# Expert gate and up weights: one 8 KB run per partition instead of two of 4 KB

### Which function is being tuned?

```python
def expert_choice_ffn(h, p):
    bsz, seq, dm = h.shape
    t = h.reshape(bsz * seq, dm)
    n_tok = t.shape[0]
    cap = EC_CAPACITY * n_tok // N_EXPERTS
    aff = jax.nn.softmax((t @ p["router_w"]).astype(jnp.float32), axis=-1)
    gate, idx = lax.top_k(aff.T, cap)
    xs = t[idx]
    hid = jax.nn.silu(jnp.einsum("ecd,edf->ecf", xs, p["exp_w_gate"])) * jnp.einsum("ecd,edf->ecf", xs, p["exp_w_up"])
    out = jnp.einsum("ecf,efd->ecd", hid, p["exp_w_down"]) * gate[..., None].astype(t.dtype)
    y = jnp.zeros_like(t).at[idx.reshape(-1)].add(out.reshape(-1, dm).astype(t.dtype))
    return y.reshape(bsz, seq, dm)
```

### What was edited?

A partition gets rows 2p and 2p + 1 of the 256 of a gate or up block, one run of 8 KB. The first half of a buffer then belongs to the even rows and the second to the odd ones, so a pick takes every second column of 256 token columns, and the gain and the shift have to be in that order too: eight matmuls with every second column of the identity and one copy put them into a new tile `paired`, in `project_out`. The down weights stay as they were.

```diff
         with ExitStack() as ffn:
...
+            late = dict(paired=sb(ffn, "paired", [P, 2, KC, 2]), gates=sb(ffn, "gates", [P, D // 2]), ...
...
 def expert_rows(I):
-    wide = [I[n].rearrange("l e (q c p) n -> p (l e q) c n", p=P, c=2) for n in ("exp_w_gate", "exp_w_up")]
+    wide = [I[n].rearrange("l e (q p c) n -> p (l e q) (c n)", p=P, c=2) for n in ("exp_w_gate", "exp_w_up")]
...
 def project_out(...):
             for n in range(EARLY):
-                sp.dma_start(early_slots(w_early, cst)[n].rearrange("p (c n) -> p c n", c=2), block(0, n)).then_inc(S("early_loaded"), 16)
+                sp.dma_start(early_slots(w_early, cst)[n], block(0, n)).then_inc(S("early_loaded"), 16)
...
                 if n == TAIL + 1:
                     pe.wait_ge(S("router"), 1)
                     pe.wait_ge(S("gates"), 2)
+                    for j, src in enumerate((gain[:, 1], modT[:, 3 * KC:4 * KC, :])):
+                        for c in range(2):
+                            chosen = C("ident").rearrange("p (m c) -> p c m", c=2)[:, c]
+                            for half in range(2):
+                                cols = ps[7][64 * half:64 * half + 64, 64 + 2 * KC * j:64 + 2 * KC * (j + 1)].rearrange("p (q c a) -> p c q a", c=2, a=2)[:, c]
+                                pe.matmul(cols, chosen,
+                                          src.rearrange("p (q h) a -> p h q a", h=2)[:, half], start=True, stop=True)
...
                 if n == TAIL + 2:
                     dve.wait_ge(S("shift_in"), 1)
+                    V.tensor_copy(paired[:].rearrange("p j k a -> p (j k a)"), ps[7][:, 64:64 + 4 * KC])
...
 def experts(...):
-                    dst = w[g % RING].rearrange("p (c n) -> p c n", c=2) if n < UPS or e == LAST else w[g % RING]
+                    dst = w[g % RING].rearrange("p (c n) -> p c n", c=2) if n >= UPS and e == LAST else w[g % RING]
...
-                    pe.matmul(ps[bank + k % 2][:, 0:PACK * CAPC], xtok0(k), ohc[...], start=True, stop=True).then_inc(S("pick_c"), 1)
+                    pe.matmul(ps[bank + k % 2][:, 0:PACK * CAPC], tokens(0, k), ohc[...], start=True, stop=True).then_inc(S("pick_c"), 1)
                     for t in range(2):
-                        mm = pe.matmul(ps[2 + k % 2][:, 0:PACK * CAPS], xtok[:, 1 + t, k * P:(k + 1) * P],
+                        mm = pe.matmul(ps[2 + k % 2][:, 0:PACK * CAPS], tokens(1 + t, k),
                                        ohs[...], start=(t == 0), stop=(t == 1))
...
-            def xtok0(k):
-                return xtok[:, 0, k * P:(k + 1) * P]
+            def tokens(t, k):
+                return xtok[:, t, (k // 2) * 2 * P:(k // 2 + 1) * 2 * P].rearrange("p (m c) -> p c m", c=2)[:, k % 2]
...
-                                         bias=modT[:, 3 * KC + k, 0:1], scale=gain[:, 1, k, 0:1]).then_inc(S("picked_s"), 1)
+                                         bias=paired[:, 1, k, 0:1], scale=paired[:, 0, k, 0:1]).then_inc(S("picked_s"), 1)
...
-                                    ..., gain[:, 1, k, 1:2], modT[:, 3 * KC + k, 1:2],
+                                    ..., paired[:, 0, k, 1:2], paired[:, 1, k, 1:2],
```

More of the change, by code:

```diff
@@ L167, in program @@
             w_early = sb(ffn, "w_early", [P, EARLY - 1, 2048])
-            late = dict(gates=sb(ffn, "gates", [P, D // 2]), gfin=sb(ffn, "gfin", [P, D]), shifts=sb(ffn, "shifts", [P, 48]),
+            late = dict(paired=sb(ffn, "paired", [P, 2, KC, 2]), gates=sb(ffn, "gates", [P, D // 2]), gfin=sb(ffn, "gfin", [P, D]), shifts=sb(ffn, "shifts", [P, 48]),
                         w_early=w_early, acc=acc, sums=acc[:, 0:T], xtok=xtok)
@@ L1775, in expert_rows, with project_out @@
     return block
-def project_out(nc, I, O, table, S, sb, ps, cst, par, modT, gain, xT, C, mixed, gates, gfin, w_early, acc, sums, shifts, xtok):
+def project_out(nc, I, O, table, S, sb, ps, cst, par, modT, gain, xT, C, mixed, paired, gates, gfin, w_early, acc, sums, shifts, xtok):
     RING, BANKS = 4, 3
@@ L1920, with experts @@
 PACK = 4
-def experts(nc, I, O, table, S, sb, ps, cst, par, modT, gain, xT, C, arena, gates, gfin, w_early, acc, sums, shifts, xtok):
+def experts(nc, I, O, table, S, sb, ps, cst, par, modT, gain, xT, C, arena, paired, gates, gfin, w_early, acc, sums, shifts, xtok):
     HOME = 2 * KC * T // 2048
@@ L2029, in pick @@
                         pe.wait_ge(S("picked_s"), i - 1)
-                    pe.matmul(ps[bank + k % 2][:, 0:PACK * CAPC], xtok0(k), ohc[:, PACK * g:PACK * (g + 1)].rearrange("p e c -> p (e c)"), start=True, stop=True).then_inc(S("pick_c"), 1)
+                    pe.matmul(ps[bank + k % 2][:, 0:PACK * CAPC], tokens(0, k), ohc[:, PACK * g:PACK * (g + 1)].rearrange("p e c -> p (e c)"), start=True, stop=True).then_inc(S("pick_c"), 1)
                     for t in range(2):
-                        mm = pe.matmul(ps[2 + k % 2][:, 0:PACK * CAPS], xtok[:, 1 + t, k * P:(k + 1) * P],
+                        mm = pe.matmul(ps[2 + k % 2][:, 0:PACK * CAPS], tokens(1 + t, k),
                                        ohs[:, t, PACK * g:PACK * (g + 1)].rearrange("p e c -> p (e c)"), start=(t == 0), stop=(t == 1))
                     mm.then_inc(S("pick_s"), 1)
-            def xtok0(k):
-                return xtok[:, 0, k * P:(k + 1) * P]
+            def tokens(t, k):
+                return xtok[:, t, (k // 2) * 2 * P:(k // 2 + 1) * 2 * P].rearrange("p (m c) -> p c m", c=2)[:, k % 2]
             def scatter(e, i):
@@ L2258, in pick @@
                     V.tensor_scalar(picked[:, k, 0:PACK * SLOTS].rearrange("p (e s) -> p e s", s=SLOTS)[:, :, 0:CAPC],
-                                    ps[(0 if g else 4) + k % 2][:, 0:PACK * CAPC].rearrange("p (e c) -> p e c", e=PACK), gain[:, 1, k, 1:2], modT[:, 3 * KC + k, 1:2],
+                                    ps[(0 if g else 4) + k % 2][:, 0:PACK * CAPC].rearrange("p (e c) -> p e c", e=PACK), paired[:, 0, k, 1:2], paired[:, 1, k, 1:2],
                                     ALU.mult, ALU.add).then_inc(S("picked_c"), 1)
```

### What does the profiler show before the change?

The page is one execution under the profiler, slowest core; times in us unless marked ns, Lnnn a source line. Parts: engine busy times, 40 slices in busy tenths (PEclk is TensorE's granted clock), DMA queues, the critical chain, the costliest instruction groups (busy, mean ns, idle before and its releaser), DMA issues. The chain is left out here.

```text
span 2297.1 us, 38484 instructions
## 1 busy us (share of the span) xinstructions
PE 2112.5 (92%) x16477; PEld 1072.9 (47%) x16477; DVE 835.5 (36%) x1832; ACT 402.2 (18%) x809; POOL 158.0 (7%) x188
## 2 busy tenths in 40 slices
PE   6799999999999999999999799989988999899886
PEld 2355455456666666666666543233322432243222
DVE  2234444535566666656431212222222221222113
ACT  2122222212332233222111110001000100010002
POOL 0000111101111101101101000000000000000000
PEclk9999999999999999999999899999999999999998
DMA  9965999932211121111225499999999999999996
GB/s 384 355 190 186 327 346 351 325 79 62 52 48 44 43 53 50 44 42 43 64 69 152 177 379 414 415 415 415 415 415 415 415 414 414 415 414 415 414 415 262
DMA packets 271345, 594.00 MB, mean 259 GB/s; under 512 B 24893, under 2 KB 165463, under 8 KB 251095
## 3 DMA queue, kind: packets, MB, share of 16 engines
q1 hardware_dynamic: 253783, 524.61, 61.1%
q0 software_dynamic: 17408, 67.11, 7.6%
HBM read 586.86 MB, written 4.82 MB: 258 GB/s over the span
## 5 line engine op out<-in xcount | busy, mean ns | idle before, releaser
L2075 PE MATMUL bank<-arena,picked 128*64 128x512 f32 x928 | 257.4, 610 | 23.3 <-DMA arena<-exp_w_up 19.7
L1231 PE MATMUL bank<-arena,w_rkv 128*128 128x384 f32 x736 | 271.7, 502 | 4.4 <-ACT raw_rkv L1468 4.4
L2277 DVE TENSOR_TENSOR x_sum<-x_sum,bank 128x512 f32<-128x512 f32 x180 | 115.5, 684 | 324.4 <-PE bank L2055 324.4
L2075 PE MATMUL bank<-w_early,picked 128*64 128x512 f32 x640 | 180.6, 605 | 12.2 <-DMA w_early<-exp_w_up 10.6
L1231 PEld LDWEIGHTS bank<-arena,w_rkv 128*128 128x128 f32 x736 | 130.1, 189 | 89.7 <-issue 17.4
L832 PE MATMUL bank<-arena,w_xz 128*128 128x384 f32 x448 | 155.0, 494 | 2.5 <-DMA w_xz<-w_in 2.5
L2075 PEld LDWEIGHTS bank<-arena,picked 128*64 128x64 f32 x928 | 78.2, 139 | 162.8 <-issue 162.4
L2164 ACT COPY gu<-bank 112x512 f32<-112x512 f32 x32 | 17.2, 589 | 657.4 <-PE bank L2075 657.4
L2075 PE MATMUL bank<-w_exp,picked 128*64 128x512 f32 x328 | 114.3, 608 | 10.0 <-DMA w_early<-exp_w_up 5.0
L1203 POOL TENSOR_TENSOR WI<-WX,cst 128x384 f32<-128x384 f32 x80 | 81.0, 1028 | 588.1 <-DVE WX L1673 384.4
L832 PEld LDWEIGHTS bank<-arena,w_xz 128*128 128x128 f32 x448 | 81.7, 190 | 80.1 <-issue 28.5
(11 more groups left out here) (434 smaller groups left out, 2892.6 us busy)
## 6 DMA issues: line engine op xcount, KB each, us to landing
w_ada<-w_ada POOLq DMA_DIRECT2D x64, 1024.0 KB, 8.4
arena<-exp_w_down SPq DMA_DIRECT2D x60, 1024.0 KB, 18.8
arena<-exp_w_up SPq DMA_DIRECT2D x58, 1024.0 KB, 18.5
arena<-exp_w_gate SPq DMA_DIRECT2D x58, 1024.0 KB, 18.7
w_early<-exp_w_up SPq DMA_DIRECT2D x41, 1024.0 KB, 18.6
w_early<-exp_w_down SPq DMA_DIRECT2D x40, 1024.0 KB, 19.3
w_early<-exp_w_gate SPq DMA_DIRECT2D x39, 1024.0 KB, 18.8
w_ada<-w_ada SPq DMA_DIRECT2D x32, 1024.0 KB, 11.4
```

Source lines behind the costliest of these rows:

```text
L1231: mm = pe.matmul(ps[feed_bank(i)][:, 0:T], spare[:, n] if first else w[:, m % 3, n % 8], hT[:, n % KC], start=(n % KC == 0), stop=(n % KC ...
L2075: mm = pe.matmul(ps[b][COLS[j], :], picked[:, k, at:at + 64], halves[j][:, c * 1024 + b * 512:c * 1024 + (b + 1) * 512], start=(k == 0), s ...
L2277: V.tensor_tensor(y, y if e else x, ps[(LAST_BANKS[i // 2 % 3] if e == LAST else 6) + i % 2][:], ALU.add).then_inc(S("added"), 1)
```

### What were the times without the change?

| | |
|---|---|
| time, median of 3 runs | 2297.72 us (2294.72 to 2304.19) |
| profiled execution, its span | 2297.1 us |
| PE busy in the span | 2112.5 us (92%) |
| DVE, ACT, POOL busy | 835.5, 402.2, 158.0 us |
| moved by DMA | 594.00 MB |
| chain that ended last: PE, DMA | 22%, 19% of the span |
| 1380 to 2297 us: packets under 8 KB, of all | 67369 of 81741 |
| 1380 to 2297 us: PE at L2075 waited for exp_w_up in `arena`, `w_early`, `w_exp` | 24.9, 15.7, 7.1 us |
| 1380 to 2297 us: SyncE's queue waited for PE at L2075, at L2099 | 256.4, 118.4 us |
| small matmul of `project_out`, L1863, two columns, x32 | median 184 ns |

### Faster or slower?

The kernel now needs 0.62% less time.

| | |
|---|---|
| time after, median of 4 runs | 2283.64 us (2282.29 to 2285.35) |
| ratio to the kernel before, 95% interval | 0.9938 [0.9925, 0.9950] |
| profiled execution, its span | 2283.2 us (before 2297.1) |
| packets of the whole execution | 238577 (before 271345), the same 594.00 MB |

What follows compares the result with a forecast made beforehand. The DMA stream of expert weights was taken to set the pace, with PE close behind. 2297.7 us less 16 for faster gate and up plus 3 of added cost gave about 2285, set at 2284 us, range 2274 to 2294.

Steps and rivals of the forecast that it cites:

- the sum: Whole kernel: 2297.7 - 16 + 3, about 2285 us; set at 2284 since the stream's first stretch may also gain.
- The DMA bounds the expert phase: Expert phase: DMA never idle, share 1.01 to 1.03; PE, busy 55.76 of 60 us, waits and could follow a faster stream.
- The rate follows the length of a run: Expert weight stream: gate and up, at 411 GB/s in 4 KB runs, would reach down's 422 in 8 KB runs.
- the mixture: Rival, expert stream: 422 GB/s belongs to mixture or down matrix, about 2301 us; within 0.5% had 0.35, slower 0.05.
- The size of the gain: Expert phase: an expert's gate and up take 39.8 instead of 40.8 us, 1.05 us less; about 16 us in all.
- 15 of 16 experts: Expert phase: count of experts that gain, as PE and its start pace the first ring of blocks.
- The cost: Before and at the start of the expert stream: 2 us for added matmuls and copy, 1 us for strided picks.
- The other side: Gate and up stay at 411 GB/s, added work and slower picks remain: about 2301 us; within 0.5% 0.35, slower 0.05.

### Why was the prediction right?

The main cause of the outcome: a run of 8 KB moves faster than two of 4 KB, and the stream of expert weights sets the pace. Gate and up, two thirds of an expert's 25.2 MB, went from 411 to 422 GB/s. The change was forecast at 2284 us and measured at 2283.64, 0.9938 of the time before. The mechanism and the size of the gain came out as forecast. That the time was hit to half a us is luck: runs of one kernel lie several us apart (before: 2294.72 to 2304.19), and the price of the added work, 3 us in the sum, is less than 1 us in the traces.

**The DMA bounds the expert phase.** Said because the DMA engines' share was 1.02 to 1.03 in the stretches shown (the forecast wrote 1.01 to 1.03), while PE was busy 55.76 of 60 us. Right: after the change PE was busy 57.09 of the 60 us and the stream still never paused, 420 to 423 GB/s in each slice of 57 us from 1370 us almost to the end. PE's waits for exp_w_up blocks shrank from 47.7 us to 34.2:

```profile
PE bank L2084 <- DMA arena<-exp_w_up: 17.6, 17, 3.1
PE bank L2084 <- DMA w_early<-exp_w_up: 11.1, 12, 3.1
...
PE bank L2084 <- DMA w_exp<-exp_w_up: 5.5, 6, 3.1
```

(the kernel after, from 1380 us on: us in total, times, longest).

**The rate follows the length of a run.** This was the step that the whole forecast stood on: in the kernel before, the stretch in which the down weights landed (runs of 8 KB) moved 422 GB/s, those of gate and up (4 KB) 411. It could have been the matrix, the mixture or the order of addresses. Three runs exclude these. With the changed rows in the same partitions, but loaded as two runs of 4 KB (each a DMA of its own, the other two runs have one per block), gate and up fell back to 411 to 412 GB/s and the time to 1.0006 of the kernel before. With down loaded in runs of 4 KB its stretch fell to 410 while gate and up kept 422 (2292.82 us, 0.9965). With gate and up in runs of 2 KB they moved at 387 (2336.72 us, 1.0152).

The three rates lie close to one line. On one of 16 engines 8 KB take 310.6 ns as one run (8192 B at 422/16 GB/s), 318.9 as two at 411, 338.7 as four at 387. That is 8.3 ns for the second run and 9.9 for each of the next two, where 1 GB/s of rounding is about 0.8 ns: some 8 to 10 ns for each run (packet), whatever its length. Taken off the 310.6 ns, they leave 301 to 303 ns for the bytes, or 433 to 436 GB/s. Where on the way from memory to SBUF the 8 to 10 ns arise, no run shows.

The Trainium skill ("DMA: Bandwidth & Descriptors", "Where 436 GB/s comes from") states a ceiling of 435.2 GB/s for the ports into SBUF; what is left of the line without packets agrees with that. The same page of the Trainium skill ("Why small descriptors are slow (HBM only)") names a fixed cost of about 3 cycles per packet, which at the 850 MHz that the page gives for the fabric is an estimate of 3.5 ns; the runs here show 8 to 10 ns, and the measurement decides.

**The size of the gain.** Forecast: 1.05 us per expert, 15 of 16 experts, 16 us. The chain of waits shows 4.2 and 4.1 us for four experts each, 1.04 per expert. From its first block to the first store the stream became 17.1 us shorter, 1 us more than the sum. Up to expert 1, where PE paces much of the stream, 0.8 us were gained. Over all 251 gate and up blocks that are loaded in this phase (263 MB) the two rates give 16.7 us, and 1 GB/s in one rate is 1.5 us; so the rates are known too roughly to tell whether 15 was the right count of experts. With the loads changed alone the stream became 16.0 us shorter.

**The cost.** Forecast: 3 us, 2 for the added matmuls and 1 for the strided picks. In the trace after, the 16 passes take 0.8 us (start, us, what):

```profile
1208.39 0.42 PE L1867 MATMUL bank<-gain,cst 128*64 128x16 f32 x8
1208.65 0.40 PE L1867 MATMUL bank<-modT,cst 128*64 128x16 f32 x8
```

So they were oversized; and the forecast's own 16 passes at 0.18 us make 2.9 us and not the 2 that it wrote. The picks became 5 ns longer per matmul (328 to 333 and 302 to 307 ns), 0.5 us for the first pack's 96.

The stream began 3.2 us later all the same, and the traces tell what that is made of. `project_out` itself began 0.9 us later, ahead of anything that was changed. The rest can be measured from its first matmul with left-over weights (the first of the two times in a row) to the first block of the stream. That is 115.0 us in the kernel before (1186.3 to 1301.33) and 117.4 after (1187.2 to 1304.57):

```profile
L1851 PE MATMUL bank<-arena x6: 486/486/590, 1186.3 to 1190.9; 128*128 128x384 f32 x6
...
L1851 PE MATMUL bank<-arena x6: 486/486/590, 1187.2 to 1191.9; 128*128 128x384 f32 x6
```

With the loads changed alone, without the added matmuls, it is 116.8 us:

```profile
L1851 PE MATMUL bank<-arena x6: 486/486/590, 1185.3 to 1189.9; 128*128 128x384 f32 x6
...
1302.08 0.33 SPq L1985 DMA_DIRECT2D arena<-exp_w_up  x1
```

In the other profiled run without them (the kernel before with gate and up in runs of 2 KB) it is 116.7, and in the four others with them 117.2 to 117.3. So the added work costs 0.4 to 0.7 us. The other 1.7 to 1.8 us come from a stretch at a lower clock: in the kernel after 0.92 from 1206 to 1212 us and 0.79 from 1212 to 1218, a loss of (0.08 + 0.21) x 6 = 1.7 us; with the loads alone 0.77 from 1206 to 1212 and 0.95 from 1212 to 1218, again 1.7. The clock fell in those runs without the added matmuls too, so it isn't their doing.

The term of 3 us thus came out by two parts that the sum didn't have, the clock and the later start of `project_out`; that they filled it up is luck. The times alone don't resolve the cost: with the loads alone the kernel took 2283.75 us, ratio 0.9923 [0.9910, 0.9937] against 0.9938 [0.9925, 0.9950].

**The other side.** The forecast named 2301 us for the case in which gate and up stay at 411 GB/s while the added work remains. Nearly that case, with the changed rows and the added work but two runs of 4 KB as two DMAs, took 2300.38 us, 1.0006 [0.9995, 1.0017] of the kernel before in the same series; the forecast's 2301 is 1.0014 of its own. So the road to no gain was priced within the noise, though with the same 3 us in it.

### What carries over to other kernels?

Where a stream of weights sets the pace, look at GB/s in short stretches, cut by which matrix is landing: two rates within one saturated stream show what a different layout is worth before it is built. That the length of the run makes the two rates has to be tested, as other things differ between the matrices. Which rows a partition holds is free to choose as long as both operands of the matmul follow the same order; the strided weights cost 5 ns per pick matmul here, and nothing that the time of the kernel shows. So a run can be made as long as the buffer. But such a gain is limited to the fixed time per packet, here 8 to 10 ns in 310, and it needs a PE that has that much time left.

### What did the runs show that was not expected?

A block cut into two DMAs of 64 partitions each moves at about half the rate, 224 GB/s over 200 us (later in that execution up to 345) against 422, in the same runs of 8 KB and with a DMA share of 1.02: the engines count as busy and the packets take longer. Cut by rows, over all 128 partitions, the second DMA costs nothing that can be seen (411 to 412 GB/s, as with one DMA and runs of 4 KB). The Trainium skill ("DMA: Bandwidth & Descriptors", "Rules for kernel authors") says that two transfers to disjoint partition halves serialize, and advises one transfer over all 128 partitions. The traces agree with the advice and give it a price, 224 to 345 GB/s against 422; why the rate falls so far, and why it rose later, no run here shows.

A faster stream had longer landing times. The page's section on DMA issues, before and after (count, KB each, median us from issue to landing):

```profile
arena<-exp_w_up SPq DMA_DIRECT2D x58, 1024.0 KB, 18.5
```

```profile
arena<-exp_w_up SPq DMA_DIRECT2D x58, 1024.0 KB, 25.6
```

At 415 and 422 GB/s that is 7.7 and 10.8 MB in flight. With runs of 2 KB, the slowest stream of the three, it was 14.2 us. SyncE also waited longer for a buffer to come free: from 1380 us on its queue waited 301.8 and 150.0 us for PE's two matmuls, before 256.4 and 118.4. It fits this that with fewer packets per block SyncE can put more blocks into the queue, but that limit was not tested. The time from issue to landing here tells how full the queue is, not how fast it is.

The PE clock fell for a few us around the start of `project_out` in seven of the eight profiled runs, whatever their edit. PE was part-idle from 1186 to 1200 us (10.11 of 14 us busy in the kernel after) and busy all the time from 1200 us on. With gate and up in runs of 2 KB, and in the two runs with blocks cut by partitions, the clock fell in the first of these stretches, to 0.88 from 1186 to 1200. In four others it fell in the second: 0.77 from 1206 to 1212 us with the loads alone, 0.92 there and 0.79 from 1212 to 1218 in the kernel after, 0.72 from 1212 to 1218 with down in runs of 4 KB, 0.74 from 1206 to 1212 with gate and up as two DMAs. In the kernel before it was 1.00 throughout, after 11.20 of 14 us. Of the two levels, 1.2 and 2.4 GHz, such a mean is a mixture. What sets it off was not found.
